# State part of a chunked scan computed with channels on partitions

### What does this kernel compute?

```python
a_cs = jnp.cumsum(dt * A, axis=2)
cb = jnp.einsum('bclgn,bcsgn->bclsg', Cm, Bm)
y_diag = jnp.einsum('bclsge,bcsgep->bclgep', cb[..., None] * decay, xdt)
chunk_states = jnp.einsum('bcsgn,bcsgep->bcgepn', Bm, xdt * to_end[..., None])
chunk_decay = jnp.exp(a_cs[:, :, -1])
def step(s, inp):
    dec, st = inp
    return dec[..., None, None] * s + st, s
s_fin, s_in = lax.scan(step, s0, (jnp.moveaxis(chunk_decay, 1, 0), jnp.moveaxis(chunk_states, 1, 0)))
y_off = jnp.einsum('bclgn,bcgepn->bclgep', Cm, s_in) * jnp.exp(a_cs)[..., None]
y = y_diag + y_off
```

### What was edited?

The state product takes the state as the stationary operand, in four products of 128 by 128, so that its result has channels on partitions. It is scaled by exp(a_cs) along tokens, which is loaded for each chunk from `acs_rows` in DRAM, broadcast over 64 partitions for each head, and put through Exp on ScalarE; the column form `acs_e` goes, and so do the transposes back. The first chunk of a group has no state product, no decay of the state and no addition of it; the state is copied rather than cleared and added. The accumulators of scan and filling projections swap from group to group (`ca`, `za`). Four whole projections precede the first chunk of a group after the first, instead of five; the fifth becomes filling, six of its eight parts ahead of the first chunk. ScalarE copies z for the first three tiles and applies SiLU to them behind its chunk loop.

```diff
@@ memory
-        acs_e = a("acs_e", [P, TT, G * E])
+        eacs1 = a("eacs1", [P, XT, P])
+        eacs = [Area(eacs0_at)("eacs0", [P, XT, P]), eacs1]
@@ TensorE
                 def chunk_in(c):
-                    if c == 1:
+                    if c:
                         pe.wait_ge(xde_ready, m)
-                    elif c:
-                        pe.wait_ge(y_back, m - 1)
...
                 def chunk_off(c):
-                    if c:
-                        pe.wait_ge(ynat_ready, TT * g + c)
-                    pe.wait_ge(s_ready, 9 * g + c + 1)
-                    pe.matmul(acc[1][:, 1024:1536], bc[:, 1, c * P:(c + 1) * P], S[:, :], start=True, stop=True).then_inc(yoff_done, 1)
+                    pe.wait_ge(s_ready, TT * g + c)
+                    pe.wait_ge(yoff_scaled, (TT - 1) * g + c - 1)
+                    for i in range(XT):
+                        ins = pe.matmul(acc[ca][:, 1024 + i * P:1024 + (i + 1) * P], S[:, i * P:(i + 1) * P], bc[:, 1, c * P:(c + 1) * P],
+                                        start=True, stop=True)
+                    ins.then_inc(yoff_done, 1)
...
-                def chunk_out(c):
...
-                    for i in range(XT):
-                        ins = pe.transpose(M0[:, i * P:(i + 1) * P], y_nat[:, i * P:(i + 1) * P], ident)
-                    ins.then_inc(y_turned, 1)
...
-                for a in (0, 1, 0, 1) if g else (1, 0, 1):
+                for a in (ca, za, ca) if g else (za, ca):
                     project(a)
+                fills = ((2, 2), (1, 2), (1, 2), (1, 2), (1, 2), (2, 2), (1, 2), (1, 2))
...
+                fill(6)
                 pe.wait_ge(conved, 6 * g + 6)
                 chunk_in(0)
-                all_moved(1)
-                fills = ((1, 1, 1), (1, 1, 1), (1, 1, 0), (1, 1, 1), (1, 1, 1), (1, 1, 0), (1, 2, 1), (1, 2, 1))
...
+                all_moved(ca)
+                fill(fills[0][0])
+                chunk_in(1)
+                chunk_diag(0)
+                fill(fills[0][1])
+                for c in range(1, TT):
                     chunk_off(c)
                     if c < TT - 1:
                         chunk_in(c + 1)
+                    fill(fills[c][0])
                     chunk_diag(c)
+                    fill(fills[c][1])
@@ ScalarE
+            def e_load(g, c):
...
+                for half in range(2):
+                    act.dma_start(eacs[c % 2][64 * half:64 * half + 64, :, :],
+                                  acs_rows[c, E * g + half:E * g + E:2, :].partition_broadcast(64)).then_inc(e_loaded, 16)
+            def e_exp(g, c):
+                act.wait_ge(e_loaded, 32 * ((TT - 1) * g + c))
+                act.activation(eacs[c % 2][:, :, :], eacs[c % 2][:, :, :], ACT.Exp).then_inc(e_ready, 1)
...
-                z_in(0, 1, ACT.Silu)
...
+                for i in range(XT - 1):
+                    act.activation(zb[:, i, :], zb[:, i, :], ACT.Silu).then_inc(z_ready, 1)
+                z_in(3, za, ACT.Silu)
@@ VectorE, in the loop over chunks
-                    dve.wait_ge(yoff_done, m + 1)
-                    dve.tensor_tensor(v8(y_nat[:, :]), v8(acc[1][:, 1024:1536]), per_head(acs_e, c), ALU.mult).then_inc(ynat_ready, 1)
+                    if c:
+                        dve.wait_ge(yoff_done, (TT - 1) * g + c)
+                        dve.wait_ge(e_ready, (TT - 1) * g + c)
+                        dve.tensor_tensor(eacs[c % 2][:, :, :], acc[ca][:, 1024:1536].rearrange("p (i l) -> p i l", i=XT), eacs[c % 2][:, :, :],
+                                          ALU.mult).then_inc(yoff_scaled, 1)
...
-                    dve.tensor_tensor(S[:, :], acc[1][:, 512:1024], S[:, :], ALU.add).then_inc(s_ready, 1)
-                    dve.wait_ge(y_turned, m + 1)
-                    dve.wait_ge(ydiag_added, m + 1)
-                    dve.tensor_tensor(xb[:, :, cs], xb[:, :, cs], M0[:, :].rearrange("p (i l) -> p i l", i=XT), ALU.add).then_inc(y_back, 1)
+                    if c:
+                        dve.wait_ge(s_decayed, (TT - 1) * g + c)
+                        dve.tensor_tensor(S[:, :], acc[ca][:, 512:1024], S[:, :], ALU.add).then_inc(s_ready, 1)
+                        dve.wait_ge(ydiag_added, m + 1)
+                        dve.wait_ge(yoff_scaled, (TT - 1) * g + c)
+                        dve.tensor_tensor(xb[:, :, cs], xb[:, :, cs], eacs[c % 2][:, :, :], ALU.add).then_inc(y_back, 1)
+                    else:
...
+                        dve.tensor_copy(S[:, :], acc[ca][:, 512:1024]).then_inc(s_ready, 1)
```

More of the change, by code:

```diff
@@ L247, in build @@
         dt_all = a("dt_all", [P, 9, G * E])
-        dta = a("dta", [P, 9, G * E])
+        dta = Area(a.at)("dta", [P, 9, G * E])
+        eacs1 = a("eacs1", [P, XT, P])
         acs_p = a("acs_p", [P, TT, G * E])
-        acs_e = a("acs_e", [P, TT, G * E])
         toe = a("toe", [P, TT, G * E])
@@ L283, in build @@
         b_nat = a("b_nat", [P, 2, P])
-        y_nat = a("y_nat", [P, 512])
+        eacs0_at = a.at
+        s_out = a("s_out", [P, 512])
+        eacs = [Area(eacs0_at)("eacs0", [P, XT, P]), eacs1]
         S = a("S", [P, 512])
-        s_out = y_nat
         st = a("st", [P, 2, XT, N])
@@ L452, in build @@
         y_stored = [sem(f"y_stored{i}") for i in range(4)]
-        y_turned = sem("y_turned")
         ydiag_done = sem("ydiag_done")
         yn_ready = sem("yn_ready")
-        ynat_ready = sem("ynat_ready")
+        yoff_scaled = sem("yoff_scaled")
+        e_loaded = sem("e_loaded")
+        e_ready = sem("e_ready")
         ydiag_added = sem("ydiag_added")
@@ L736, in sample @@
                     pool.wait_ge(st_loaded[q], 64 * g + 16 * (b // 2 + 1))
-                    pool.wait_ge(dt_step, 7)
+                    pool.wait_ge(dt_step, 6)
                     pool.tensor_tensor(st[:, q], st[:, q], dab[:, xs, b].unsqueeze(2).to_broadcast([P, XT, N]), ALU.mult)\
@@ L1368, in ssm_group @@
             def ssm_group(g, last):
+                ca, za = g % 2, 1 - g % 2
                 def chunk_in(c):
@@ L1400, in chunk_diag @@
                         half = slice(64 * (e % 2), 64 * (e % 2) + 64)
-                        ins = pe.matmul(acc[1][half, e // 2 * P:(e // 2 + 1) * P], xdt[:, c % 2, e * 64:(e + 1) * 64], dec[m % 3][:, e, :],
+                        ins = pe.matmul(acc[ca][half, e // 2 * P:(e // 2 + 1) * P], xdt[:, c % 2, e * 64:(e + 1) * 64], dec[m % 3][:, e, :],
                                         start=e < 2, stop=e >= E - 2)
@@ L1405, in chunk_diag @@
                     pe.wait_ge(bnat_ready, m + 1)
-                    pe.matmul(acc[1][:, 512:1024], b_nat[:, c % 2, :], xde[:, c % 2, :], start=True, stop=True).then_inc(s_done, 1)
-                def chunk_out(c):
[L1409 to L1414, removed]
-                    for i in range(XT):
-                        ins = pe.transpose(M0[:, i * P:(i + 1) * P], y_nat[:, i * P:(i + 1) * P], ident)
-                    ins.then_inc(y_turned, 1)
[L1419 to L1422, removed]
+                    pe.matmul(acc[ca][:, 512:1024], b_nat[:, c % 2, :], xde[:, c % 2, :], start=True, stop=True).then_inc(s_done, 1)
+                project(za if g else ca)
                 pe.wait_ge(s_conved, 2 * g + 1)
@@ L1426, in ssm_group, with fill @@
                 ins.then_inc(bc_rowed, 1)
-                for a in (0, 1, 0, 1) if g else (1, 0, 1):
+                for a in (ca, za, ca) if g else (za, ca):
                     project(a)
+                fills = ((2, 2), (1, 2), (1, 2), (1, 2), (1, 2), (2, 2), (1, 2), (1, 2))
+                k = KT
+                def fill(n):
+                    nonlocal k, unit
+                    for _ in range(n):
+                        if k == KT:
+                            unit = take()
+                            begin(za)
+                            k = 0
+                        project_part(za, unit[0], unit[1], (k,))
+                        k += 1
+                unit = None
+                fill(6)
                 pe.wait_ge(conved, 6 * g + 6)
                 chunk_in(0)
-                all_moved(1)
-                fills = ((1, 1, 1), (1, 1, 1), (1, 1, 0), (1, 1, 1), (1, 1, 1), (1, 1, 0), (1, 2, 1), (1, 2, 1))
[L1434 to L1439, removed]
+                all_moved(ca)
[4 more added lines that the diff above has]
+                for c in range(1, TT):
                     chunk_off(c)
@@ L1442, in ssm_group @@
                         chunk_in(c + 1)
[L1443 to L1448, removed]
-                    chunk_diag(c)
[L1450 to L1456, removed]
+                    fill(fills[c][0])
+                    chunk_diag(c)
+                    fill(fills[c][1])
+                pe.wait_ge(s_ready, 8 * g + 8)
+                pe.wait_ge(xde_ready, 8 * g + 8)
                 for i in range(XT):
@@ L1460, in ssm_group @@
                 pe.wait_ge(ydiag_added, 8 * g + 8)
+                pe.wait_ge(yoff_scaled, 7 * g + 7)
                 if not last:
-                    project(1)
```

(115 more changed lines are left out.)

### What did one profiled run look like?

The page is one execution under the profiler, slowest core; times in us unless marked ns, Lnnn a source line. Parts: engine busy times, 40 slices in busy tenths (PEclk is TensorE's granted clock), DMA queues, the critical chain, the costliest instruction groups (busy, mean ns, idle before and its releaser), DMA issues.

```text
span 2304.1 us, 35238 instructions
## 1 busy us (share of the span) xinstructions
PE 2223.0 (96%) x14625; PEld 2124.5 (92%) x14625; DVE 1278.4 (55%) x1925; ACT 728.8 (32%) x1340; POOL 850.0 (37%) x437
## 2 busy tenths in 40 slices
PE   7999999999999999999999999999999999999997
PEld 7989999999999999899889889989988998899987
DVE  4655355332323336445595783687378368774456
ACT  4532011000000003422355653355255335342235
POOL 0014435333333445332203544553354444343321
PEclk9999999999999999999999999999999999999999
DMA  7641111111111112433312322242232224143332
GB/s 235 203 138 51 42 50 46 44 49 46 46 46 46 46 46 85 144 123 110 112 37 81 105 88 65 73 126 82 60 108 90 60 76 128 42 138 120 119 130 92
DMA packets 256712, 202.99 MB, mean 88 GB/s; under 512 B 7483, under 2 KB 239627, under 8 KB 255541
## 3 DMA queue, kind: packets, MB, share of 16 engines
q1 hardware_dynamic: 206302, 128.81, 19.0%
q10 hardware_dynamic: 50279, 72.35, 9.3%
HBM read 180.68 MB, written 21.14 MB: 88 GB/s over the span
## 4 chain that ended last, share of the span: by engine, by line
PE 78%; DVE 13%; ACT 4%; DMA 3%; issue 2%; ACTq 0%; DVEq 0%; SPq 0%
PE acc L805 43%; PE acc L834 12%; PE acc L1102 5%; PE acc L998 2%; PE acc L862 2%; PE acc L1249 2%; DVE bc L2519 1%; PE acc L1406 1%; PE acc L1401 1%; DMA w_raw<-in_w_xa_k 1%; PE acc L1391 1%; PE acc L1216 1%; DVE xsq_sum L2225 1%; PE acc L1048 1%; PE M L1230 1%
## 5 line engine op out<-in xcount | busy, mean ns | idle before, releaser
L668 POOL TENSOR_TENSOR w_hi<-w_raw,zero 128x1024 fp32r<-128x1024 f32 x147 | 291.1, 1980 | 1131.5 <-PE acc L805 787.5
L805 PE MATMUL acc<-h_hi,w_hi 128*128 128x344 f32 x2472 | 553.2, 332 | 11.0 <-DVE q_lo L2364 4.3
L805 PE MATMUL acc<-h_lo,w_hi 128*128 128x344 f32 x2472 | 527.1, 322 | 0.0
L805 PE MATMUL acc<-h_hi,w_lo 128*128 128x344 f32 x2472 | 524.1, 320 | 0.0
L805 PEld LDWEIGHTS acc<-h_hi,w_hi 128*128 128x128 f32 x2472 | 414.1, 189 | 33.1 <-issue 23.8
L805 PEld LDWEIGHTS acc<-h_lo,w_hi 128*128 128x128 f32 x2472 | 420.1, 190 | 0.0
L805 PEld LDWEIGHTS acc<-h_hi,w_lo 128*128 128x128 f32 x2472 | 415.0, 189 | 0.0
L671 POOL TENSOR_TENSOR w_lo<-w_raw,w_hi 128x1024 fp32r<-128x1024 f32 x147 | 390.3, 2655 | 11.6
L2217 DVE TENSOR_TENSOR x<-acc,x 128x1032 f32<-128x1032 f32 x144 | 177.0, 1231 | 280.1 <-PE acc L834 217.6
L2519 DVE SCALAR_TENSOR_TENSOR xb<-raw,prm,xb 128x1024 f32<-128x1024 f32 x48 | 95.9, 1999 | 112.9 <-ACT xb L1880 111.7
L1744 ACT ACTIVATE prob<-M,mx,nrstd 128x256 f32<-128x256 f32 x64 | 36.1, 565 | 173.1 <-DVE mx L2394 140.6
(11 more groups left out here) (386 smaller groups left out, 3937.7 us busy)
## 6 DMA issues: line engine op xcount, KB each, us to landing
w_raw<-in_w_in_even SPq DMA_DIRECT2D x48, 512.0 KB, 3.9
w_raw<-in_w_in_odd SPq DMA_DIRECT2D x41, 512.0 KB, 3.8
cache<-in_cache_mem_k ACTq DMA_DIRECT2D x16, 1024.0 KB, 7.7
cache<-in_cache_mem_v ACTq DMA_DIRECT2D x16, 1024.0 KB, 5.1
dec<-acs_rows ACTq DMA_DIRECT2D x32, 512.0 KB, 3.7
w_raw<-in_w_xa_k SPq DMA_DIRECT2D x16, 512.0 KB, 5.8
w_raw<-in_w_xa_v SPq DMA_DIRECT2D x16, 512.0 KB, 4.2
w_raw<-in_w_out_even SPq DMA_DIRECT2D x16, 512.0 KB, 3.6
```

Of the source, the lines that this page charges most:

```text
L668: pool.tensor_tensor(hi, raw_ap, zcol.to_broadcast([P, width]), ALU.add).then_inc(w_hi_done, 1)
L805: ins = pe.matmul(acc[a][:, n * 512:n * 512 + CH], wt[:, s, w], mv[:, k, n * CH:(n + 1) * CH], start=(k == 0 and j == 0), stop=(k == KT - ...
```

### What were the times without the change?

| what | before |
|---|---|
| time, median of 3 runs (lowest to highest) | 2300.73 us (2299.78 to 2303.31) |
| profiled execution's own time / its span | 2305.95 us / 2304.1 us |
| mean granted TensorE clock | 0.992 |
| TensorE (PE) busy | 2223.0 us, 96% |
| VectorE (DVE) busy | 1278.4 us, 55% |
| ScalarE (ACT) busy | 728.8 us, 32% |
| GpSimd (POOL) busy | 850.0 us, 37% |
| chain that ended last, by engine | PE 78%, DVE 13%, ACT 4%, DMA 3%, issue 2% |

### What was expected?

TensorE, busy 96% of the span, was taken to bound the kernel. Its terms, -11.5 - 1.8 + 7.3 - 11, sum to -17 us; with 3 us given back for VectorE, 2287 us was expected, between 2273 and 2301 us.

### Did it help?

About level: a run takes 0.35% more time than it did.

The changed kernel takes 2309.48 us, the median of seven runs (2308.60 to 2315.24), against 2302.33 us for the kernel before in seven runs. The ratio is 1.0035, with a 95% interval of 1.0025 to 1.0045: slower by some 7 us, where 2287 us was forecast.

The account below looks back on a forecast made before the run.

Parts of the forecast that it names:

- TensorE bounds the scan, and its work falls: Whole kernel: TensorE busy 96% of the span, projection products filling its gaps in the scan, so its work and idle time count.
- the terms for work: TensorE in the scan: transposes back removed -11.5 us, first-chunk state products removed -1.8, small state products added +7.3.
- Four small products cost 7.3 us more than one large one: The 28 remaining state products on TensorE: about 0.72 us a set for 0.46 us, +7.3 us in all.
- About 11 us of waiting are won: TensorE's waits before state products and transposes in: 11 us won, with six projection steps ahead of the first chunk.
- the 12.6 us it drew on: TensorE's waits before: 5.1 us before state products, 7.5 us of weight loads before the transposes in.
- the 17 us of the sum: TensorE's terms in the scan: -11.5 - 1.8 + 7.3 - 11 = -17 us.
- VectorE's chunk of 8.4 us costs 3 us: Middle chunks: VectorE some 8.4 us against TensorE's 8.1, with slack in other chunks, so 3 us given back.
- TensorE's side, some 8.1 us for a chunk with three projection steps: Middle chunk of the scan: TensorE with three projection steps takes about 8.1 us, estimated from the listed operations.
- The addition of y: VectorE over 28 chunks: 686 ns from PSUM becomes 1218 ns reading SBUF alone, about +15 us.
- Six projection steps ahead of the first chunk cover the wait there: Start of a group's scan: six projection steps go ahead of the first chunk, counted within the 11 us of waiting won.
- The way named as the strongest to a slower kernel: VectorE paces every middle chunk, late gating delays group ends 5 us or more, small products dearer: 2308 us; slower 0.14.

### Why was the prediction wrong?

The change was forecast to take 17 us off TensorE and to give 3 us back to VectorE; it made the kernel 7 us slower. The main cause is that TensorE's saved work came back as waiting, first of all for the state S, which VectorE makes too late. In the trace of the changed kernel TensorE waits 17.1 us for S (3.6 us before), 7.1 us for the last x tile ahead of the first chunk (none before) and 4.2 us for copies of z (1.4 us before). S is late because of the sample reductions, four reductions of 128 by 128 of one sample's state that stand behind each chunk in VectorE's queue: left out of the changed kernel they gave 13.7 us and the wait for S was gone; left out of the kernel before, 5.1 us. With the sample reductions left out, the transfers of the exponentials' input left out and eight projection steps ahead of the first chunk instead of six, the kernel took 2278.1 us, against 2296.6 us for the kernel before without the reductions. So up to 18.5 us of gain is there, and the waits took it and some 7 us more.

- **TensorE bounds the scan, and its work falls.** Right, and the saving was put too low: the terms for work come to 11.5 + 1.8 - 7.3 = 6.0 us, but busy time of TensorE fell from 2221.5 to 2205.2 us between the two kernels without sample reductions, by 16.3 us. About 5 us of the difference is the next term; where the rest comes from was not traced.
- **Four small products cost 7.3 us more than one large one.** This term was mis-sized. Put alone into the kernel before, 32 sets cost 2.3 us (ratio 1.001, 1.000 to 1.002). The 0.46 us for the large product was taken in the last chunk, where a projection step follows and takes 1.04 us for its first three products in place of 0.72; elsewhere it is 0.85 us from start to next operation, and 0.88 us for the four small ones. With 2 us in its place the forecast would have been even lower, so this did not cause the miss.
- **About 11 us of waiting are won.** This step failed. Of the 12.6 us it drew on, 7.5 were waits of weight loads, which overlap products: the products of the transposes in had 0.0 us of idle time before the change, and in 28 chunks they started 1.3 us in all later behind the state product than in the shortest case (0.86 us). The wait for S, 3.6 us, did not go but grew to 17.1. Others came, and TensorE's idle time grew by 19.2 us in the profiled executions. Even with the three causes above taken away it was 73.4 us, against 74.9 us in the kernel before without the reductions. That the 18.5 us won there are close to the 17 us of the sum is luck: they are work, and not waiting.
- **VectorE's chunk of 8.4 us costs 3 us.** This step failed too, and with it the sign of the forecast. TensorE's side, some 8.1 us for a chunk with three projection steps, was right: it is 8.0 us in the kernel without the three waits. VectorE's side added up durations of the kernel before as if they were fixed. The listed operations come to 8.4 us only with the sample reductions at their old 1.1 us a chunk (35.3 us in 32 chunks), the others to 7.35 us; after the change these took 1.9 us in the mean, 59.8 us in all, and 5.1 us in the first chunk of group one, because GpSimd's weight split now falls on them: 11 of the 128 start inside a split, where none did before, and last until it has ended. That is read from the traces; no run took the split away alone. The reductions stand in VectorE's queue behind one S and ahead of the next. So a chunk in which S was late lasted as long as 10.4 us (1518.20 to 1528.60). The loss by the reductions rose from 5.1 to 13.7 us, so they cost the change 8.6 us. The addition of y, now out of SBUF, was priced at the 1218 ns of the state times its decay; its median is 681 ns and its mean 1033, so the 28 of them take 28.9 us where 32 took 22.0. Those 1218 ns were themselves the mean of an operation held up by GpSimd: its shortest case in the same trace is 678 ns, and 24 of its 32 cases started inside a GpSimd instruction and lasted until 0.54 or 0.55 us after it.
- **Six projection steps ahead of the first chunk cover the wait there.** They last 8.5 us (six times 1.42), where the convolution behind the last x tile takes 10.2 us, and TensorE stood 1.8 us in each of the four groups. With eight steps the kernel took 2302.7 us, 6.8 us less, and that wait was gone.
- **The way named as the strongest to a slower kernel** was VectorE setting the pace of the middle chunks, at 2308 us. VectorE being late is what came, but in 11 of the 28 chunks that have a state product, not in every middle chunk; the small products were not dearer, and the gating was not late: TensorE's wait for the token sums behind it went from 2.2 to 1.8 us. That 2308 us lies near the measured 2309.5 us is in part luck. It deserved more than 14 in 100: before the change S was already late in one chunk of each group, 3.6 us in four places.
- **ScalarE's transfers of the exponentials' input**, which fill 38.2 us of its idle time, look like a cause in the profile and in the chain that ended last. Without them the kernel took 2305.8 us, 3.7 us less, with the wait for S still at 17.5 us.

What each wait costs alone does not add up: 13.7, 6.8 and 3.7 us come to 24.2 us, while taking all three away gave 31.4 us (2309.5 to 2278.1). One way in which that comes about is seen: taking one away let another grow. Without the reductions the wait for copies of z rose from 4.2 to 10.5 us.

### What carries over to other kernels?

Work taken from the busiest engine is a gain only as far as the engines that feed it can keep up, so write the in-order queue of the next engine for one whole period, with the operations that the diff does not show, and compare it with the new period. When work is moved, follow what its start sets off: here TensorE's filling releases GpSimd's weight split, and after the change VectorE's reductions and that split came to lie on each other. Set a mean duration beside the same operation's shortest case before using it as a price: here the excess was a wait for a neighbour, and it changed when the neighbour moved.

### What did the runs show of the hardware?

VectorE operations that read two operands from SBUF and start inside a GpSimd instruction last until that instruction has ended and then for a time that goes with their size. In the changed kernel reductions of 0.28 us became 1.55, 2.44 and 1.13 us, each ending 0.14 or 0.15 us after a GpSimd instruction. An addition of y that started at 1537.62, while GpSimd was in a split, took 2.10 us instead of 0.68; it and the other ten long ones, of 512 columns, ended 0.54 or 0.55 us after. Operations with one operand in PSUM were not held: S from PSUM plus S took 682 to 693 ns in all 28 cases, of which 5 started inside a GpSimd instruction. The Trainium skill, on the page "SBUF — State Buffer" in the section "Terms", says that the port pair which VectorE and GpSimd share is locked by one of them for a full instruction while the other is blocked; the ends above agree with that. The Trainium skill's page "GPSIMD Engine Reference", section "1. Specifications", limits the contention to VectorE instructions in a two-port mode or with two SBUF inputs, and these rows agree.

TensorE's clock fell after a wait. Windows of the changed kernel (busy us of each engine and its instructions, then the granted clock, DMA share, GB/s):

```profile
1510.00:1520.00 10.00, 9.40 (x72) 8.33 (x71) 6.74 (x9) 6.11 (x17) 7.52 (x5) 1.00 0.48 120
1520.00:1530.00 10.00, 7.74 (x52) 6.61 (x51) 8.95 (x18) 6.34 (x16) 5.85 (x5) 0.92 0.55 154
1530.00:1540.00 10.00, 10.00 (x69) 9.13 (x68) 8.92 (x18) 6.20 (x16) 5.03 (x5) 0.91 0.77 217
```

After 2.26 us of standing for S, the four state products that began at 1528.60 took 2.08 us instead of 1.05, as at 1.2 GHz in place of 2.4 GHz. So a wait can cost somewhat more than its length; in the two windows the lower clock took at most 10 x (0.08 + 0.09) = 1.7 us, an estimate. The trace has such a stretch at the lower level beside each of the three waits for S of more than 2 us (2.26, 2.14 and 2.11 us, at 1528.60, 1732.88 and 1936.85), and one beside a wait for the last x tile (1.78 us, at 1480.49). The trace of the kernel before has none from 1238 to 1982, the time of its scan. What these stretches cost the kernel was not measured apart.
